# Head preparation folded into the input projection, its modulation sums moved into the merge

**Profile.** One profiled execution on the slowest core, in us unless ns is written; L12 is line 12 of the kernel. 1 busy time (PEld: TensorE's weight loads), 2 busy tenths in 40 slices (PEclk: granted clock), 3 DMA queues, 4 the chain that ended last, 5 costly groups with the idle time before them and its releaser, 6 DMA issues. The chain is left out here.

```text
span 3834.7 us, 61857 instructions
## 1 busy us (share of the span) xinstructions
PE 3444.3 (90%) x19918; PEld 2996.8 (78%) x19918; DVE 2576.3 (67%) x5193; ACT 1792.1 (47%) x3301; POOL 70.6 (2%) x62
## 2 busy tenths in 40 slices
PE   4889879999999996789799899999968899898798
PEld 3767767788888886677687788888857789687697
DVE  5675559877777777575569777777766466545565
ACT  2344415855555553354228655555533345444353
POOL 0010000000000000010000000000000200000000
PEclk8989989999999998899899999999989899999899
DMA  6623432277777766315432377777744054453253
GB/s 225 229 62 123 169 107 88 65 231 235 238 246 243 238 209 197 119 51 181 139 112 69 121 250 239 235 245 245 237 155 138 6 206 162 147 191 107 89 181 115
DMA packets 271505, 637.17 MB, mean 166 GB/s; under 512 B 38911, under 2 KB 90647, under 8 KB 265198
## 3 DMA queue, kind: packets, MB, share of 16 engines
q1 hardware_dynamic: 233122, 561.56, 44.7%
q10 hardware_dynamic: 38220, 73.55, 5.7%
HBM read 633.89 MB, written 1.15 MB: 166 GB/s over the span
## 5 line engine op out<-in xcount | busy, mean ns | idle before, releaser
L147 PE MATMUL experts_ps_h<-uP_lo,experts_u_hi 128*128 128x256 f32 x1728 | 489.0, 283 | 0.0
L148 PE MATMUL experts_ps_h<-uP_hi,experts_u_lo 128*128 128x256 f32 x1728 | 488.9, 283 | 0.0
L146 PE MATMUL experts_ps_h<-uP_hi,experts_u_hi 128*128 128x256 f32 x1728 | 487.9, 282 | 0.0
L138 ACT ACTIVATE experts_u_hi<-kept 128x512 fp32r<-128x512 f32 x432 | 268.9, 631 | 353.7 <-PE experts_ps_h L148 349.5
L141 DVE TENSOR_TENSOR experts_v_lo<-u_w,experts_v_hi 128x512 fp32r<-128x512 f32 x432 | 299.1, 692 | 163.2 <-ACT experts_v_hi L138 160.1
L141 DVE TENSOR_TENSOR experts_u_lo<-kept,experts_u_hi 128x512 fp32r<-128x512 f32 x432 | 291.6, 689 | 154.2 <-ACT experts_u_hi L138 141.2
L138 ACT ACTIVATE experts_v_hi<-u_w 128x512 fp32r<-128x512 f32 x432 | 272.3, 630 | 202.5 <-PE expert_y L148 202.4
L146 PE MATMUL expert_y<-experts_v_hi,experts_w_hi 128*128 128x512 f32 x864 | 343.1, 397 | 1.1 <-DVE experts_w_lo L141 1.1
L147 PE MATMUL expert_y<-experts_v_lo,experts_w_hi 128*128 128x512 f32 x864 | 338.3, 392 | 0.0
L146 PEld LDWEIGHTS experts_ps_h<-uP_hi,experts_u_hi 128*128 128x128 f32 x1728 | 330.9, 191 | 8.4
L147 PEld LDWEIGHTS experts_ps_h<-uP_lo,experts_u_hi 128*128 128x128 f32 x1728 | 330.9, 191 | 8.4
(11 more groups left out here) (554 smaller groups left out, 8048.5 us busy)
## 6 DMA issues: line engine op xcount, KB each, us to landing
u_w<-in_peer_v SPq DMA_DIRECT2D x256, 512.0 KB, 4.4
kept<-in_peer_u SPq DMA_DIRECT2D x216, 512.0 KB, 4.4
kept<-in_ada_w_all ACTq DMA_DIRECT2D x140, 512.0 KB, 5.3
up_w<-in_ffn_w_up SPq DMA_DIRECT2D x44, 1024.0 KB, 5.8
od_in_w<-in_od_w_in SPq DMA_DIRECT2D x36, 1024.0 KB, 5.1
in_w<-in_w_in SPq DMA_DIRECT2D x48, 752.0 KB, 5.6
turns<-in_w_gate SPq DMA_DIRECT2D x32, 1024.0 KB, 5.2
down_w<-in_ffn_w_down SPq DMA_DIRECT2D x44, 512.0 KB, 3.7
```

What stands on the lines that cost most here:

```text
L138: return act.activation(self.hi[at], value, ACT.Copy)
L146: pe.matmul(out, left.hi[left_at], right.hi[right_at], start=start, stop=False, skip_group_check=skip)
L147: pe.matmul(out, left.hi[left_at], right.lo[right_at], start=False, stop=False, skip_group_check=skip)
L148: return pe.matmul(out, left.lo[left_at], right.hi[right_at], start=False, stop=stop, skip_group_check=skip)
```

**Old kernel.**

| what | value |
|---|---|
| time, median of 3 | 3837.61 us (3837.2 to 3837.64) |
| span of the profiled execution | 3834.7 us |
| TensorE matmul busy, whole span | 3444.3 us (90%) |
| VectorE busy / ScalarE busy | 2576.3 us (67%) / 1792.1 us (47%) |
| one 128x512 sum of the expert stage's modulation on VectorE (280 of them) | 750 ns |
| window 66 to 180 us (first layer's projection and the rows behind it): TensorE / VectorE busy, granted clock | 108.28 / 86.31 us, 0.98 |
| window 180 to 214.7 us (head preparation): TensorE / VectorE busy, granted clock | 20.07 / 20.73 us, 0.71 |
| window 319 to 479 us (merge and the following output projection's weights): TensorE / VectorE busy, granted clock | 147.21 / 84.65 us, 0.94 |

**Task.**

```python
mod = c_act @ ada_w[l] + ada_b[l]
sh_mix, sc_mix, g_mix, sh_ffn, sc_ffn, g_ffn = jnp.split(mod, 6, axis=-1)
u = modulate(x, sh_mix, sc_mix)
(qa, ka, va, cq, ckv, krope, qc, kc, vc, qd, kd, vd) = jnp.split(u @ w_in[l], IN_SPLITS, axis=-1)
# cq is 384 wide, ckv 256, krope 32; qa, qc, kc, vc, qd, kd, vd 512 each; ka, va 128 each: 4512 in all
q  = rms_norm(cq, q_norm) @ q_up ;  kv = rms_norm(ckv, kv_norm) @ kv_up
# rotary embedding on qa, ka, qc, kc, krope and the rotary part of q; then four attentions
merged = sum_n sigmoid(u @ w_gate[l, n]) * (branches[n] @ w_branch[l, n])
x = layer_norm(DN_ALPHA * x + g_mix * (merged @ w_out[l]), ...)
```

**Change tried.**

`project` and `prepare_heads` become one function, in which all engines' programs are written out for the 12 chunks. The chunks run in the order 2, 3, 0, 1, 4 to 11, so that the latents come first. TensorE's turns of the latents stand behind chunk 4, its products with the up matrices behind chunks 5 and 6; VectorE's work on the heads stands between its low parts; the small loads go between the weight pieces. The temporary tiles of the rotation lie in the memory of `merged`. The modulation sums leave the projection and go into the merge, as 6 units of 512 columns in the first layer and 3 in the second, one to a step; each has its own sum on TensorE, its copy, and its store. The merge's loop of two rounds is written out.

```diff
-def project(nc, name, xP, n_total, NW, pre, dst, next_mod=None):
-        work = NextModulation(s, chunks // UNROLL, UNROLL, *next_mod) if next_mod else None
...
-def prepare_heads(nc, name, g, proj, qsw, q_gain, kv_gain, q_up, kv_up, mq, mkv, kcat, rope64, rope32):
+IN_W = 376
+IN_ORDER = (2, 3, 0, 1, 4, 5, 6, 7, 8, 9, 10, 11)
+def project_and_prepare(nc, name, g, xP, pre, proj, scratch, qsw, q_gain, ...):
...
             @block.sync
+                for q in range(pre.slots, CHUNKS * HALVES):
+                    pieces.load(sync, q, q % pre.slots)
+                    if q == 5:
+                        sync.dma_start(gain[:, 0:Q_RANK], row_of(q_gain)).then_inc(gain_in, 16)
...
+                    if q == 7:
+                        sync.dma_start(w_up[0][:], rows_first(q_up)).then_inc(up_in[0], 16)
+                    if q == 9:
+                        sync.dma_start(w_up[1][:], rows_first(kv_up)).then_inc(up_in[1], 16)
             @block.tensor
+                for n in range(CHUNKS):
...
+                        mm.then_inc(pieces.used, 1)
+                    if n == 4:
+                        turn_in(pe, ps_h, cn, CH, g.ident, cn_done, turned)
+                    if n == 5:
+                        pe.wait_ge(cnT_done, 2 * TB)
+                        up_products(0)
+                    if n == 6:
+                        up_products(1)
             @block.scalar
+                    if n == 3:
+                        act.wait_ge(sums_done, 2 * TB)
+                        act.activation(sd[:], sd[:], ACT.Sqrt).then_inc(root_done, 1)
+                    if n == 5:
+                        turn_out(act, ps_h, cnT, 0, CH, turned, cnT_done)
+                    if n == 6:
+                        ups_out(0)
+                    if n == 7:
+                        ups_out(1)
             @block.vector
+                        pieces.lo(dve, q, q % pre.slots, h, q // pre.slots + 1)
+                        if q == 5:
+                            square_sums()
+                        if q == 6:
+                            shared_keys()
+                        if q == 7:
+                            scale_latents()
+                        if q == 9:
+                            window_heads(0)
+                        if q == 11:
+                            window_heads(1)
+                        if q == 13:
+                            diff_heads(0, QC, 6)
...
+                        if q == 18:
+                            latent_queries(1)

+class MergeModulation:
+    CW, QUARTERS = 512, 4
+    def load(self, sync, n, q):
...
+        sync.dma_start(self.w[:, q], self.cols[:, 2 * q:2 * q + 2, self.at(n)]).then_inc(self.w_in[q], 16)
+    def add(self, dve, n, q):
...
+        dve.wait_ge(self.w_in[q], 16 * (n + 1))
+        for v in range(2):
+            k = 2 * q + v
+            if k:
+                dve.wait_ge(self.added, KD * n + k)
+            dve.scalar_tensor_tensor(out=acc, in0=self.w[:, q, v], scalar=self.silu[:, k:k + 1], ...).then_inc(self.added, 1)
+    def store(self, sync, n):
+        sync.wait_ge(self.row_done, n + 1)
+        sync.dma_start(self.row_out.unsqueeze(0)[:, self.at(n)], self.row[:, n % 2]).then_inc(self.stored[n % 2], 16)

-def merge_branches(nc, name, uP, oP, pre, merged, then_load):
+def merge_branches(nc, name, uP, oP, pre, merged, mod, then_load):
             def _(sync):
+                for q in range(work.QUARTERS):
+                    work.load(sync, 0, q)
+                for n in range(1, STEPS):
+                    half, j = divmod(n, NB)
                     for p in range(PER):
+                        sync.wait_ge(pieces.split, 2 * ((n - 1) * PER + p + 1))
                         pre.load(sync, (half, j, p), p, pre.sources)
+                        if n < work.units:
+                            work.load(sync, n, p)
+                            if p == PER - 1:
+                                work.load(sync, n, PER)
+                    if n <= work.units:
+                        work.store(sync, n - 1)
             def _(pe):
-                with pe.Fori(0, D // NW) as half:
+                for n in range(STEPS):
...
+                        if p == 0 and 1 <= n <= work.units:
+                            work.sum(pe, n - 1, bank_of(n - 1))
             def _(act):
+                        if p == 2 and 1 <= n <= work.units:
+                            work.keep(act, n - 1, bank_of(n - 1))
             def _(dve):
+                        lo(n, p)
+                        if p == 1 and n:
+                            add(n - 1)
+                        if n < work.units:
+                            work.add(dve, n, p)
+                            if p == PER - 1:
+                                work.add(dve, n, PER)
```

More of the change, by code:

```diff
@@ L623, in prepare_heads @@
     QW, KVW = MLA_H * MLA_QK // 2, MLA_H * 2 * NOPE // 2
+    assert CHUNKS * NW == D_IN and pre.slots == 4
     with stage(nc, name) as s:
+        pieces = Pieces(s, pre, "piece", NW)
         gain = s.sb("gain", [P, Q_RANK + KV_RANK])
@@ new lines, in _, with up_products @@
+            @block.tensor
+            def _(pe):
+                def up_products(b):
+                    for j, k0, k1, width in ((0, 0, Q_RANK // P, QW), (1, Q_RANK // P, CH, KVW)):
+                        pe.wait_ge(up_in[j], 16)
+                        for h in range(2):
+                            bank = 2 * j + h
+                            if b:
+                                pe.wait_ge(up_done, bank + 1)
+                            for k in range(k0, k1):
+                                mm = pe.matmul(ps_h[:, bank, 0:width], cnT[:, k, b * P:(b + 1) * P],
+                                               w_up[j][:, k - k0, h * width:(h + 1) * width], start=k == k0, stop=k == k1 - 1)
+                            mm.then_inc(mm_done, 1)
+                pe.sem_inc(pieces.used, 2)
+                stay_awake(pe, ps[:, 1, 0, 0:T], xP.hi[:, 0, 0:P], xP.hi[:, 0], 20)
+                for n in range(CHUNKS):
+                    if n >= 2:
+                        pe.wait_ge(copied, n - 1)
+                    for h in range(HALVES):
+                        pe.wait_ge(pieces.split, n * HALVES + (h + 1))
+                        for b in range(TB):
+                            for k in range(Pieces.K):
+                                kk = h * Pieces.K + k
+                                mm = split_matmul(pe, ps[:, n % 2, b, 0:NW], xP, (slice(None), kk, slice(b * P, (b + 1) * P)),
+                                                  pieces.parts[h], (slice(None), k), kk == 0, kk == KD - 1)
+                        mm.then_inc(pieces.used, 1)
[6 more added lines that the diff above has]
+                        up_products(1)
@@ new lines, in _, with copy_out, ups_out @@
+            @block.scalar
+            def _(act):
+                def copy_out(n):
+                    at = IN_ORDER[n] * NW
+                    act.wait_ge(pieces.used, n * HALVES + (HALVES + 2))
+                    act.activation(proj[:, :, at:at + NW], ps[:, n % 2, :, 0:NW], ACT.Copy).then_inc(copied, 1)
+                def ups_out(b):
+                    for bank, (dst, width) in enumerate(((mq, QW), (mq, QW), (mkv, KVW), (mkv, KVW))):
+                        h = bank % 2
+                        act.wait_ge(mm_done, 4 * b + bank + 1)
+                        act.activation(dst[:, b, h * width:(h + 1) * width], ps_h[:, bank, 0:width], ACT.Copy).then_inc(up_done, 1)
+                for n in range(CHUNKS):
+                    for h in range(HALVES):
+                        q = n * HALVES + h
+                        pieces.hi(act, q, q % pre.slots, h, q // pre.slots + 1)
+                    if n:
+                        copy_out(n - 1)
+                    if n == 3:
[7 more added lines that the diff above has]
+                        ups_out(1)
+                copy_out(CHUNKS - 1)
@@ L653, in _ @@
                 link = Chain(dve, link_v)
[L654 to L668, removed]
@@ L669, in _, with square_sums @@
-                dve.wait_ge(tab_in, 32)
+                def square_sums():
+                    dve.wait_ge(copied, 2)
+                    for b in range(TB):
+                        for j, (col, rank, at) in enumerate(RANKS):
+                            src = proj[:, b, col:col + rank]
+                            dve.tensor_tensor_reduce(out=cn[:, b, at:at + rank], in0=src, in1=src, scale=1.0 / rank,
+                                                     scalar=LN_EPS, op0=ALU.mult, op1=ALU.add,
+                                                     accum_out=sd[:, b, j:j + 1]).then_inc(sums_done, 1)
@@ new lines, in scale_latents @@
+                def scale_latents():
+                    dve.wait_ge(root_done, 1)
+                    link(dve.reciprocal(rstd[:], sd[:]))
+                    dve.wait_ge(gain_in, 32)
+                    for b in range(TB):
+                        for j, (col, rank, at) in enumerate(RANKS):
```

(171 more changed lines are left out.)

100 lines of the change are left out of this document (37 added, 63 removed).

**Estimate beforehand.** Both projections were taken as bound by TensorE. Stretches removed (76 us) less TensorE work given back (34) gain 42 us; the merge's 13 less attention's 2 cost 11: 3837.6 - 42 + 11 = 3806.6 us, range 3793 to 3822.

**Effect.** The kernel now needs 1.5% less time.

| | before | after |
|---|---|---|
| time, median of 4 | 3837.62 us | 3779.72 us (3776.04 to 3782.95) |
| ratio, 95% interval | | 0.9853 (0.9839 to 0.9866) |
| span of the profiled execution | 3834.7 us | 3780.3 us |
| VectorE busy, whole span | 2576.3 us | 2550.6 us |

To see where, the span is cut at five places in each layer: the first work of TensorE in the projection, the start of the last projection copy, the first matmul of attention, the first work of TensorE in the merge, and the first transpose of the output projection.

The account below looks back on a forecast made before the run.

Parts of the forecast that it names:

- The stretches go, but for a copy and one barrier: Between last projection copy and attention: about 40 us go in the first layer and 36 in the second, 76 in all.
- TensorE gives 17 us a layer back: Inside the projections: up products, 15.3 us, and ten transposes, about 1.5 us, add 17 us a layer, 34 in all.
- VectorE's head work in the projection costs nothing: In the projection: VectorE's head work comes in portions of 1.5 to 3 us between low parts and is charged nothing.
- The merge only gets heavier, from 16.6 us a step: In the merge: a 16.6 us step takes on eight sums, bringing VectorE's work to 15.8 us, 95% of the step.
- Late loads and a full VectorE cost 1 us in each of nine steps, the sums on TensorE 0.45 us each: In the merge: 1 us for each of nine steps plus 4 us for nine sums on TensorE, 13 us lost.
- Attention gains 2 us by starting behind a busier TensorE: At attention's start: 2 us gained behind a busier TensorE, taken off the merge's 13 us.
- The rival that the forecast named: In the merge: late loads stall all nine steps by 5 us or more, for 3845 us; slower by over 0.2%, chance 0.05.

**Why the prediction had the direction and missed the size.**

The kernel ran 57.9 us faster; the forecast was 31 us, with 3793 us as the lower end, and it came out at 3779.7. The main cause of the gain is the one forecast: head preparation folded into the projection. The stretches between each projection's last copy and attention, with the modulation rows, the small loads, the latents' chain and the rotations, shrank from 84.5 us in both layers to 6.0, and TensorE gave back 30.5 us inside the projections. That is 48.0 us, of which the fold alone is 31.3 (from a projection's first work to attention, 137.9 and 137.2 us became 122.1 and 121.7 against a kernel in which only the sums had moved) and the move of the sums 16.7. The move cost about 13 us in the merges, so by itself it gained little, and the new order inside the merge gave 14.4 us, which the forecast did not have.

- *The stretches go, but for a copy and one barrier: 76 us.* Measured 78.5. The second layer's stretch is 40.3 us and not 41.0, which was read to ScalarE's first work of attention, 0.7 us behind TensorE's; and what stays is 3.2 and 2.8 us and not about 4. With the sums alone moved away the stretches shrank by 14.8 us over both layers; folding the heads in did the rest.
- *TensorE gives 17 us a layer back.* Measured 14.3 and 16.2 us. The work itself was sized well: ten transposes in 1.25 us (1.5 were assumed without a row) and twice 4.03 + 3.60 us of up products, 16.5 us. In the first layer 1.7 us of that is offset, since the projection ran that much faster once the sums had left (102.9 against 104.6 us in the kernel with only that change).
- *VectorE's head work in the projection costs nothing.* Right: TensorE was busy 118.87 of 118.90 us, and the projections grew by 16.0 and 16.4 us over those of the kernel with only the sums moved, no more than the 16.5 us that TensorE took in.
- *The merge only gets heavier, from 16.6 us a step; writing its loop out was charged nothing.* This is the step that failed. The 16.6 us were a mean over 47 intervals, and one of them held a stall: at the boundary of the loop's two rounds VectorE finished the old step's product and sum ahead of the new piece's low part, TensorE stood 4.5 us and ran the next 4.5 us at the 1.2 GHz level. Without it a piece takes 24 matmuls at 0.227 us and a step 16.3 us. The prediction read the part of the diff that adds to the merge and passed over the part that changes its order. With the merge alone written out in the old kernel, the merges went from 145.4 and 145.7 us to 138.3 and 138.4; with the old order alone put back into the new kernel, they went from 146.5 and 142.6 to 153.4 and 149.9. So 14.4 us of gain were left out of the sum, over half of the 27 us by which the forecast was off.
- *Late loads and a full VectorE cost 1 us in each of nine steps, the sums on TensorE 0.45 us each: 13 us.* The total was near (after less the merge only written out: 8.5 and 4.5 us, 13.0), and its parts were wrong, so this is luck. The loads do come late, and ScalarE waits 45 us for them in the first merge, but TensorE never waited for a low part there: the pieces in hand cover it. The added loads and VectorE's sums cost nothing, for with both left out the merges stayed the same to 0.2 us, while ScalarE still waited 36 us. The surplus is that of the products on TensorE, which cost 1.16 us each in its stream (10.4 us for the nine), and of a wait behind each merge that became 0.9 us longer for a reason that no run shows: 12.2 us, of 12.4 measured on one chip. With the products taken off, the merges fell by 8.5 us and not by 10.4, since TensorE then waited 1.8 us for low parts in the first.
- *Attention gains 2 us by starting behind a busier TensorE.* Measured 2.6 us in one pair of profiles, but attention over both layers took 205.6 and 207.8 us in two profiles of the kernel after, and 208.2 and 207.8 in the kernel before and in it with only the merge written out. So this is not shown.

In numbers: 31 us forecast, 6.0 us more from the two stretches and projections (48.0 against 42), 14.4 us from the boundary, and 0.6 us from attention make 52.0 us, all by the profiled executions. The rest to 57.9 us lies in stages that the change does not touch and in the runs' spread (3776 to 3783 us), and no run isolates it. The rival that the forecast named, stalls of 5 us in nine merge steps, did not come: in the first merge the memory traffic reached 265 GB/s at a DMA share of 0.74, and TensorE never waited for a low part.

**What to carry to other kernels.**

Before adding work to a stage, look in its trace for the one interval that is longer than the others, above all at a loop's boundary: a mean over the stage hides a stall, and a change that writes the loop out may remove it, which no reading of the added lines will tell. Between two stages that are both bound by TensorE, a stretch of small dependent work is worth moving into the earlier stage even when TensorE's share of it comes along: here some 16 us a layer moved in, and 41.0 and 37.5 us went, of which 9.2 and 5.6 had gone with the sums. Loads that come late are priced at the engine that sets the end, and not at the engine that waits for them: ScalarE waited 45 us here, and TensorE not at all.

**What the runs showed of the hardware.**

- One float32 product of a 128x1 weight with 128x512 stands in the profile as two instructions, 0.43 us apart, and cost TensorE's stream 1.16 us in all, 0.1 us of it in the spacing of the matmul behind it. The prediction had taken one row's spacing for the whole.
- Raising the merge's traffic from 180 to 265 GB/s (DMA share 0.51 to 0.74) did not lengthen it (146.4 and 146.5 us in the first layer), with the products in TensorE's stream both times.
- A stall of 4.5 us cost the merge about 7 us: the window behind it has a granted clock of 0.50 for 4.5 us, and the order put back alone cost 6.9 and 7.3 us where TensorE's wait is 4.1 us.
- Executions of the kernel before spread by 13 us on one chip (3829.2 to 3842.6), by 7 on another (3835.7 to 3842.6) and by 1 on the first (3837.2 to 3838.3), where the kernel after spread by 7 (3776.0 to 3783.0); the merges repeated to 0.4 us.
